# The first transfers of a trunk kernel in another order, and the wait for the identity moved

### What is the reference?

```python
def _layer(x, ...):
    z = x @ w_in + b_in                                  # 1024 -> 8 * 1024
    xr, gr, cb, cc, ch, gc, g_rnn, g_conv = split(z)
    xr_c = causal_conv4(xr) + conv4_b                    # with the carried state
    hs = rglru(xr_c, h0, w_rg_a, w_rg_x, ...)            # block-diagonal gates, then a scan over time
    y_rnn = (hs * silu(gr)) @ w_rnn_out
    y_conv = (cb * causal_conv3(cc * ch) * silu(gc)) @ w_conv_out
    m = sigmoid(g_rnn) * y_rnn + sigmoid(g_conv) * y_conv
    return layernorm(ALPHA * x + m @ w_out, ln_g, ln_b)  # residual
```

### What was edited?

It does four things. The first weight unit is issued ahead of the first block of activations, and the second half's three blocks of activations are issued one by one, behind the refills of channels 2, 3 and 4 of the first half. The identity is issued behind channel 5's refill. TensorE no longer awaits it at the start, but in each `turn`. SyncE holds the states (`stS`), the scale and shift (`GB`) and the residual blocks (`XV`) until TensorE has finished `gr` of the first half's second channel.

```diff
             def turn(f, b):
                 bk = bank("tr", f, b, 0)
+                e.wait_ge(S["d_id"], 16)
                 e.wait_ge(S["a_xt"], blk(f, b))
...
-            e.wait_ge(S["d_id"], 16)
             for f in range(NF):
...
+            load(0)
             load_x(0)
-            load(0)
             load_x(1)
             for n in range(1, 4):
                 load(n)
-            e.dma_start(out=identb[:], in_=ident_d).then_inc(S["d_id"], 16)
             e.dma_start(out=wab[:], in_=wab_d[0]).then_inc(S["d_wab"], 16)
             for n in range(4, NSLOT):
                 load(n)
-            for i in range(2, 5):
-                load_x(i)
             nxt = NSLOT
...
                     while nxt <= UNIT["gr", f, c] + NSLOT:
                         load(nxt)
                         nxt += 1
+                    if f == 0 and 2 <= c <= 4:
+                        load_x(c)
+                    if f == 0 and c == 5:
+                        e.dma_start(out=identb[:], in_=ident_d).then_inc(S["d_id"], 16)
...
             e.dma_start(out=parT[:], in_=par_d).then_inc(S["d_par"], 16)
+            e.wait_ge(S["p_gr"], end(0, 1))
             e.dma_start(out=stS[:], in_=st_in[0]).then_inc(S["d_st"], 16)
             e.dma_start(out=GB[:], in_=gb_d[0]).then_inc(S["d_gb"], 16)
             for n in range(NXV - 1):
```

### What did one profiled run look like?

The page is one execution under the profiler, slowest core; times in us unless marked ns, Lnnn a source line. Parts: engine busy times, 40 slices in busy tenths (PEclk is TensorE's granted clock), DMA queues, the critical chain, the costliest instruction groups (busy, mean ns, idle before and its releaser), DMA issues.

```text
span 2757.7 us, 46855 instructions; the slowest of 8 cores (2751.7 to 2757.7 us)
## 1 busy us (share of the span) xinstructions
PE 2684.1 (97%) x14680; PEld 1419.0 (51%) x14680; DVE 1815.7 (66%) x2361; ACT 1450.6 (53%) x2083; POOL 502.2 (18%) x918
## 2 busy tenths in 40 slices
PE   4999999999999999999999999999999999999997
PEld 1444456665444445666544444666654444466664
DVE  2884488843888358883488736887358863788636
ACT  3663286632777237772376615766237751467522
POOL 2221122211122112221112211222102211122110
PEclk9999999999999999999999999999999999999999
DMA  9645574454854556444484546645458545754443
GB/s 180 107 70 81 92 169 66 66 83 68 212 82 75 76 119 133 68 74 73 94 198 72 77 73 142 115 66 85 66 116 167 78 70 77 175 85 65 72 70 107
DMA packets 128986, 273.27 MB, mean 99 GB/s; under 512 B 13936, under 2 KB 19056, under 8 KB 128240
## 3 DMA queue, kind: packets, MB, share of 16 engines
q0 software_dynamic: 107296, 191.18, 46.0%
q1 hardware_dynamic: 21456, 79.10, 8.8%
HBM read 424.03 MB, written 37.32 MB: 167 GB/s over the span
## 4 chain that ended last, share of the span: by engine, by line
PE 89%; DVE 6%; issue 3%; DMA 1%; ACT 1%; DVEq 0%; POOL 0%; ACTq 0%; POOLq 0%
PE ps L261 84%; DVE XV L709 3%; DVE XV L700 2%; PE ps L268 2%; PE ps L346 2%; DMA identb<-ident 1%; ACT junk L500 0%; DVE lnS L697 0%; PE ps L279 0%; DVE XV L718 0%; ACT XT L411 0%; DVE lnS L713 0%; PE ps L270 0%; DVE XC L546 0%; POOL wring L732 0%
## 5 line engine op out<-in xcount | busy, mean ns | idle before, releaser
L261 PE MATMUL ps<-xb,wring 128*128 128x384 bf16 (+1 forms) x10240 | 1927.4, 348 | 38.9 <-DMA identb<-ident 38.9
L261 PEld LDWEIGHTS ps<-xb,wring 128*128 128x128 bf16 x10240 | 1002.6, 98 | 918.2 <-issue 48.9
L732 POOL DMA_DIRECT2D wring<-wall x704 | 383.7, 548 | 1689.5 <-PE ps L261 1448.3
L474 ACT ACTIVATE XC<-ps,der 128x384 f32<-128x384 f32 (+1 forms) x160 | 98.4, 625 | 572.3 <-PE ps L261 308.8
L658 DVE SCALAR_TENSOR_TENSOR XC<-XC,ps 128x384 f32<-128x384 f32 (+1 forms) x160 | 97.3, 608 | 444.6 <-PE ps L261 444.6
L437 ACT ACTIVATE SGC<-ps,parT 128x384 f32<-128x384 f32 (+1 forms) x160 | 98.8, 623 | 325.5 <-PE ps L261 325.4
L546 DVE SCALAR_TENSOR_TENSOR XC<-XR,parT,XC 128x1024 f32<-128x1024 bf16 (+1 forms) x192 | 263.5, 1372 | 5.0 <-DVE XC L546 0.5
L261 PE MATMUL ps<-pb,wring 128*128 128x384 bf16 (+1 forms) x1280 | 259.5, 347 | 0.0
L261 PE MATMUL ps<-qb,wring 128*128 128x384 bf16 (+1 forms) x1280 | 259.5, 347 | 0.0
L346 PE MATMUL ps<-wring,mb 128*128 128x512 bf16 x1088 | 240.5, 379 | 0.0
L667 DVE SCALAR_TENSOR_TENSOR V<-V,ps 128x384 f32<-128x384 f32 (+1 forms) x160 | 97.3, 608 | 144.4 <-PE ps L261 144.4
(11 more groups left out here) (75 smaller groups left out, 2382.4 us busy)
## 6 DMA issues: line engine op xcount, KB each, us to landing
wring<-wall POOLq DMA_DIRECT2D x704, 256.0 KB, 4.8
xscr<-XV SPq DMA_DIRECT2D x51, 512.0 KB, 3.8
XV<-xscr SPq DMA_DIRECT2D x51, 512.0 KB, 6.1
XV<-xin SPq DMA_DIRECT2D x17, 512.0 KB, 5.2
y<-XV SPq DMA_DIRECT2D x17, 512.0 KB, 3.4
GB<-gb_d SPq DMA_DIRECT2D x4, 1024.0 KB, 14.1
xb<-xT POOLq DMA_DIRECT2D x3, 768.0 KB, 56.3
xb<-xT POOLq DMA_DIRECT2D x2, 1024.0 KB, 26.9
```

Source lines behind the costliest of these rows:

```text
L261: ins = e.matmul(ps[:, bk, 0:N], wring[:, s, k * 128:(k + 1) * 128], src[:, k, o + col:o + col + N], start=(k == 0), stop=(k == NCH - 1))
L474: e.activation(out=XC[:, col:col + N], in_=ps[:, BANK["g1", f, j, t][0], 0:N], func=AF.Tanh, bias=dv(4, l, j), scale=0.5).then_inc(S["a_s1 ...
L732: e.dma_start(out=wring[:, n % NSLOT, :], in_=wall[n // NU // 2, n % NU]).then_inc(S["d_w%d" % (n % NSLOT)], 16)
```

### What were the times without the change?

| what | value |
| --- | --- |
| time, median of 3 runs | 2759.43 us (lowest 2759.27) |
| the profiled execution's own time | 2759.3 us |
| its span, slowest core (core 3) | 2757.7 us |
| spans of the other cores | 2751.7 to 2752.8 us |
| TensorE busy | 2684.1 us, 97% of the span |
| VectorE, ScalarE, GpSimd busy | 66%, 53%, 18% |
| first matmul | 38.86 us after the span's start |

### What happened to the run time?

The kernel now needs 0.61% less time.

The changed kernel takes 2742.72 us (median), 16.7 us less than the 2759.43 us of before; the ratio is 0.9939, with a 95% interval of 0.992 to 0.9959. The profiled execution took 2743.34 us, its slowest core (core 0) spans 2741.8 us, the others 2734.0 to 2741.2 us. In some executions of either kernel the cores of one die or of both ran at a lower clock and the time was longer; the medians count these executions, the ratios leave them out.

A forecast was written before the change was run, and what follows sets the result against it. TensorE was taken to bound the kernel nearly everywhere except its start; moving the second block's matmuls from near 42.3 to about 20.5 us gains some 21.5 us, giving 2738 us, 8 times in 10 within 2732 to 2747.

The forecast's parts named there:

- Two costs: At the start: the first matmul waits 38.86 us for the identity, and SyncE's queue takes 13.2 us of the shared engines.
- the price of SyncE's queue: At the start: the hardware queue's packets, 8.8% of 150 us, cost 13.2 us of all engines; the change removes them.
- slack: After the start: held-back loads cost nothing, since residuals are read only in the output stage and weights run sixteen units ahead.
- the way to slower: After the start: held-back transfers (13.2 us) and activations (15 us) starve the weight ring; 28 us back gives 2766 us, chance 0.01.
- the landing of the second block: At the start: the second activation block lands near 20 us, where it took 33.8 us before.
- The sum of bytes: At the start: weight unit 0 and two activation blocks, 2.36 MB, take about 15.6 us at 151 GB/s, after some 4 us.
- the first matmul, foretold near 13 us: At the start: TensorE's first matmuls start near 13 us instead of 38.86 us, then pause for the second activation block.
- the pause between the blocks: At the start: TensorE pauses for the second activation block, assumed to cost little at a lower clock.
- the 3.4 us that the prediction counts up to the second block: Before the change: the second block's matmuls began some 3.4 us after the first matmul at 38.86 us, near 42.3 us.
- where the prediction has 13.0: From the second block's first matmul, about 20.5 us, TensorE runs through to the gates at about 33.5 us.
- the way from the gates to the end: After the gates: the head start of some 21.5 us is carried to the end, because TensorE paces the rest.
- Foretold gain: Whole kernel: some 21.5 us, 0.8%, from an earlier second block and gates, carried to the end.

### Why was the prediction right, and which terms were off?

**The main cause.** TensorE paces this kernel, and its start was late. The first matmul waited 38.86 us for the identity, which only transposes read, beside 3.88 MB on SyncE's queue and behind everything that GpSimd's queue had been given first. The change lets TensorE start once one weight unit and one activation block have landed: first matmul at 15.66 us, gates of the first channel at 37.28 us instead of 55.10 us. That head start of 17.8 us reaches the end almost whole, 16.7 us in the median. Two of the change's four parts carry it: with the identity's wait moved and SyncE's transfers held back, and GpSimd's queue in its old order, the kernel took 17.1 us less. The new order on that queue brought the second block's matmuls forward by 0.9 to 1.8 us on average, too little for the times to tell.

**Two costs, one behind the other.** The prediction held that the identity and the shared engines both delay the start. With the identity's wait moved alone the kernel took 0.9977 of the time of before (interval 0.9964 to 0.999), 6.3 us less; with SyncE's transfers held back alone 0.9964 (0.9948 to 0.9979), 9.9 us less; with both 0.9938 (0.9915 to 0.996). The two nearly add up, and neither is the whole. Moving the wait alone uncovers the next one: the second activation block still landed after 34 us. The trace shows that the two queues delay each other: holding SyncE's transfers brought the identity, on GpSimd's queue, in by 8.7 us.

**Off: the price of SyncE's queue, 13.2 us foretold.** That sum counts the whole queue, but the change leaves the parameters where they were, 0.34 MB or 1.1 us of the engines' time within the first 20 us. With the rest held back alone the second activation block, issued at about 3.2 us, landed 21.8 us later (issues of 3.2 to 4.1 us), at about 25.0 us instead of 33.8 us, 8.8 us earlier:

```profile
xb<-xT POOLq DMA_DIRECT2D x1, 1024.0 KB, 21.8
```

**Nothing was given back to transfers.** The prediction placed the held-back loads into slack, and named their collision with the weights as the way to slower, 2766 us. It did not come about: behind the start the changed kernel shows no wait of TensorE for a transfer, and in the stretch where the held-back loads are issued (SyncE's from 70.34 us, the activations from 93 to 136 us, the identity at 158 us) TensorE is busy throughout. The table by stretch (length, busy time of the engines with counts, granted clock, DMA share, GB/s):

```profile
70.00:90.00 20.00, 20.00 (x95) 9.07 (x93) 17.91 (x19) 13.31 (x17) 4.63 (x8) 1.00 0.90 227
90.00:110.00 20.00, 20.00 (x94) 9.06 (x93) 17.42 (x19) 13.37 (x17) 5.30 (x8) 1.00 0.85 130
110.00:300.00 190.00, 190.00 (x882) 86.14 (x881) 106.63 (x124) 84.15 (x106) 38.33 (x64) 1.00 0.55 84
```

**Off: the landing of the second block, 20 us foretold, 22.3 us measured.** The sum of bytes, 2.36 MB at 151 GB/s from 4 us on, came out at its end: by 20 us the software queue had moved 2.31 MB. In part that is luck, for by 13 us it had moved 1.17 MB where the sum has 1.36 MB, and it made up for that later. So the first matmul, foretold near 13 us, came at 15.66 us. The queue's rows of 0 to 13 and of 0 to 20 us (packets, MB, share of 16 engines):

```profile
q0 software_dynamic: 1029, 1.17, 76.2%
```

```profile
q0 software_dynamic: 2154, 2.31, 88.7%
```

What the sum left out is that packets of later transfers pass before the block has landed: by 22.3 us the queue had moved 2.67 MB, 0.31 MB more than the block and all that was issued ahead of it. The DMA view of 20 to 22.5 us:

```profile
DMA packets 253, 0.40 MB, mean 159 GB/s; under 512 B 22, under 2 KB 97, under 8 KB 253
```

The packets of an activation block are of 1 KB, a row of 512 bf16 (with the activations first, 333 packets carried 0.34 MB from 4 to 8 us). Only 97 of the 253 packets here are under 2 KB, and 22 of those under 512 B; the other 156 carry some 0.32 MB, 2 KB each, a row of 1024 weights, and they are weights queued behind the block. The second block's matmuls began at 22.49 us, 2.0 us later than foretold.

**Off: the pause between the blocks, taken as nearly free, cost some 2 us.** The prediction let the first eight matmuls run ahead of the second block and pause for it. Rows of the weight loads behind the pause (start, duration, idle time before):

```profile
23.30 0.15 PEld L261 LDWEIGHTS ps<-xb,wring 128*128 128x128 bf16 x1 [0.28 <-issue]
23.73 0.15 PEld L261 LDWEIGHTS ps<-xb,wring 128*128 128x128 bf16 x1 [0.28 <-issue]
24.15 0.15 PEld L261 LDWEIGHTS ps<-xb,wring 128*128 128x128 bf16 x1 [0.28 <-issue]
```

They come 0.43 us apart, one for each matmul of 512 columns, up to 28.0 us; later matmuls follow at 0.22 us. The column for the granted clock prints 1.00 in this stretch, so the pace must be read from the starts. The trace of before has the slower pace too, from its first matmul at 38.86 us to 43.5 us; eight matmuls at it are the 3.4 us that the prediction counts up to the second block. From the second block's first matmul to the gates it took 14.8 us where the prediction has 13.0. The 56 matmuls took 14.95 us; with ten unused matmuls in the pause they took 12.25 us, and the gates came at 34.74 us. With both blocks awaited first, so that there was no pause, the gates came at 39.17 us: the early block gains 1.9 of its 3.57 us (1.4 us averaged over the cores).

**Off: the way from the gates to the end is not constant.** On the slowest core it took 2702.6 us before (2757.7 less 55.10) and 2704.5 us after (2741.8 less 37.28), so 1.9 us of the head start were not seen in the profiled span. Averaged over the eight cores it was 2699.0 before, 2701.7 after, and among the cores of the changed kernel it goes from 2697.3 to 2704.5 us. The trace shows where cores part: at the boundaries of the halves, where TensorE pauses for a cast ahead of a transpose. The same boundary on cores 0 and 6 of the changed kernel:

```profile
704.21 1.01 PE L280 MATMUL ps<-identb,XT 128*128 128x128 bf16 x8 [2.70 <-ACT XT L411]
705.02 4.72 PE L261 MATMUL ps<-xb,wring 128*128 128x512 bf16 x16
```

```profile
703.63 0.61 PE L280 MATMUL ps<-identb,XT 128*128 128x128 bf16 x8 [2.70 <-ACT XT L411]
704.07 3.62 PE L261 MATMUL ps<-xb,wring 128*128 128x512 bf16 x16
```

After the same idle 2.70 us one core's transposes and matmuls are slower by 1.5 us together, the other's are not; in the 7 us around it the granted clock is 0.77 on core 0 and 1.00 on core 6. Each core has six such boundaries. In the changed kernel cores 0, 2 and 5 were slow behind five of them and took 2704.4 to 2704.5 us, core 6 behind one and took 2697.3 us, the others behind three and took 2700.2 to 2701.3 us. That the earlier start makes these drops likelier is not borne out: with both blocks awaited first the same way took 2699.2 us on average, like before, and the profiled execution of the kernel before seems to have been a quiet one. Its cores averaged 2753.0 us, but in the fifteen executions of that kernel which the ratios of the experiments count, on their chips, they averaged 2755.9 us. Against the executions on the same chip, the average over the cores fell by 6.1 us with the identity's wait moved alone, by 9.7 us with SyncE's transfers held back alone and by 16.3 us with both; the gates had come 5.8, 9.2 and 15.8 us earlier. As far as these averages show, a head start at the gates is carried to the end whole.

**The ledger.** Foretold gain 21.5 us; less 2.0 us for the late landing and 1.8 us for the slow second start gives, to rounding, the 17.8 us seen at the gates. The median gained 16.7 us; the 1.1 us between the two lie within the interval of the ratio (11 to 22 us), and no cause is shown for them. The mechanism was right; the gain was foretold more than a quarter too large, 21.5 against 16.7 us.

### What carries over to other kernels?

At this kernel's start transfers that nothing needed yet delayed the first ones needed, on the other queue too. So hold such queues until the bounding engine runs, and await an operand where it is first used; to issue first what the first instructions read gave less here, 0.9 to 1.8 us at the start. A wait named in the trace is only the last to end, so ask which lands next: here moving the wait alone gave 6 us and holding the other queue as well gave 17. Add to a transfer's bytes those that pass from behind it before it has landed, here 0.31 MB, and to a pause of the bounding engine the slower pace after it, here 56 matmuls in 14.95 instead of 12.25 us.

### What did the runs show of the hardware?

- In the first microseconds packets passed more slowly in the whole change: on the slowest core 310 (0.42 MB) in the four us from 4 to 8 us, against 302 (0.30 MB) in the two us from 14 to 16 us. Part of it is a gap from 5.1 to 5.7 us, in which the busy share of the 16 engines falls to 0.2 or less; why is not shown. With the activations ahead of the weight unit 0.34 instead of 0.42 MB were moved from 4 to 8 us, and the gates came 1.7 us later.
- After an idle time of 2.2 to 2.8 us of TensorE the next matmuls ran slower on some cores and at some boundaries and not at others, by 1.3 to 1.7 us each time; behind one boundary the granted clock of 7 us was 0.77 on one core and 1.00 on another. Between the cores of the changed kernel this made 7 us of 2740.
- The profile's clock column missed a slow stretch: 1.00 was printed from 22.4 to 27 us, where matmuls started 0.43 us apart.
